# The last norm of a four-layer trunk: row sums by token, spread back by one product

**Profile.** One profiled execution on the slowest core, in us unless ns is written; L12 is line 12 of the kernel. 1 busy time (PEld: TensorE's weight loads), 2 busy tenths in 40 slices (PEclk: granted clock), 3 DMA queues, 4 the chain that ended last, 5 costly groups with the idle time before them and its releaser, 6 DMA issues.

```text
span 1876.2 us, 27736 instructions
## 1 busy us (share of the span) xinstructions
PE 1796.8 (96%) x9958; PEld 1742.8 (93%) x9958; DVE 1083.9 (58%) x1841; ACT 714.8 (38%) x1131; POOL 227.2 (12%) x279
## 2 busy tenths in 40 slices
PE   6988899999999899999999999999999888999997
PEld 5967799999999799999999999999999778999997
DVE  6865665554477755554466665554458666555533
ACT  3345343333359343333222333333323554333331
POOL 7000300001135400000100110000140003000011
PEclk8999999999999899999999999999999999999999
DMA  7410233334333333334334333333464112433341
GB/s 243 143 56 25 68 119 128 112 123 134 126 111 101 105 123 123 112 126 130 126 114 131 114 123 124 112 123 123 134 201 137 48 35 68 134 123 125 127 140 57
DMA packets 62818, 216.94 MB, mean 116 GB/s; under 512 B 7152, under 2 KB 8768, under 8 KB 62496
## 3 DMA queue, kind: packets, MB, share of 16 engines
q1 hardware_dynamic: 59040, 203.04, 32.7%
q0 software_dynamic: 3280, 12.12, 2.2%
q10 hardware_dynamic: 432, 0.91, 0.1%
HBM read 212.38 MB, written 3.66 MB: 115 GB/s over the span
## 4 chain that ended last, share of the span: by engine, by line
PE 80%; DVE 12%; ACT 5%; issue 3%; DMA 0%; DVEq 0%; ACTq 0%
PE bank L703 25%; PE bank L702 25%; PE bank L701 25%; DVE w_lo L1270 2%; ACT lg L1096 1%; DVE lg L1512 1%; ACT w_hi L1005 1%; DVE a_lo L1278 1%; ACT a_hi L1011 1%; DVE rinv L1519 1%; DVE b_lo L1526 1%; DVE x L1300 0%; DVE qq L1616 0%; DVE cv L1587 0%; DVE q_blk L1428 0%
## 5 line engine op out<-in xcount | busy, mean ns | idle before, releaser
L701 PE MATMUL bank<-a_hi,w_hi 128*128 128x400 f32 (+2 forms) x1936 | 678.6, 351 | 24.5 <-DVE a_lo L1278 14.2
L1270 DVE TENSOR_TENSOR w_lo<-raw,w_hi 128x1024 fp32r<-128x1024 f32 x382 | 491.4, 1289 | 317.7 <-ACT w_hi L1005 316.5
L702 PE MATMUL bank<-a_lo,w_hi 128*128 128x400 f32 (+2 forms) x1936 | 669.6, 346 | 0.0
L703 PE MATMUL bank<-a_hi,w_lo 128*128 128x400 f32 (+2 forms) x1936 | 669.0, 346 | 0.0
L1005 ACT ACTIVATE w_hi<-raw 128x1024 fp32r<-128x1024 f32 x382 | 400.2, 1053 | 342.3 <-PE bank L703 336.4
L701 PEld LDWEIGHTS bank<-a_hi,w_hi 128*128 128x128 f32 (+1 forms) x1936 | 365.0, 189 | 33.6 <-DVE a_lo L1278 20.3
L703 PEld LDWEIGHTS bank<-a_hi,w_lo 128*128 128x128 f32 (+1 forms) x1936 | 367.3, 190 | 1.0
L702 PEld LDWEIGHTS bank<-a_lo,w_hi 128*128 128x128 f32 (+1 forms) x1936 | 365.2, 189 | 2.9 <-issue 0.7
L703 PE MATMUL bank<-h_hi,w_lo 128*128 128x400 f32 (+1 forms) x704 | 241.5, 343 | 0.0
L702 PE MATMUL bank<-h_lo,w_hi 128*128 128x400 f32 (+1 forms) x704 | 241.3, 343 | 0.0
L701 PE MATMUL bank<-h_hi,w_hi 128*128 128x400 f32 (+1 forms) x704 | 240.9, 342 | 0.0
(11 more groups left out here) (234 smaller groups left out, 1772.9 us busy)
## 6 DMA issues: line engine op xcount, KB each, us to landing
raw<-in_w_all SPq DMA_DIRECT2D x382, 512.0 KB, 3.4
bias_p<-rel_scratch POOLq DMA_DIRECT2D x2, 2176.0 KB, 11.0
k_s<-in_ck_t POOLq DMA_DIRECT2D x4, 512.0 KB, 7.4
v_c<-in_cv POOLq DMA_DIRECT2D x2, 1024.0 KB, 15.7
out_y_t<-yg SPq DMA_DIRECT2D x4, 384.0 KB, 2.6
ki_s<-in_cki_t POOLq DMA_DIRECT2D x4, 256.0 KB, 5.2
x<-in_x_t ACTq DMA_DIRECT2D x2, 400.0 KB, 6.4
x<-in_x_t SPq DMA_DIRECT2D x2, 400.0 KB, 6.6
```

Source lines behind the costliest of these rows:

```text
L701: pe.matmul(out, wh, hi[:, kc, c0:T], start=(first and n == 0), stop=False)
L702: pe.matmul(out, wh, lo[:, kc, c0:T], start=False, stop=False)
L703: mm = pe.matmul(out, wl, hi[:, kc, c0:T], start=False, stop=(last and n == len(blocks) - 1))
L1270: nc.vector.tensor_tensor(w_lo[:, s, :], raw[:, s, :], w_hi[:, s, :].bitcast(F32), ALU.subtract).then_inc(lo_ready, 1)
```

**Old kernel.**

- median of 3 executions: 1876.96 us (1876.04 to 1877.17)
- the profiled execution: 1878.01 us, span 1876.2 us
- busy PE / DVE / ACT / POOL: 1796.8 / 1083.9 / 714.8 / 227.2 us
- matrix products of layers (L701, L702, L703) in the chain that ended last: 25% of the span each
- stores of y: 4, 384 KB each, 2.6 us from issue to landing

**Task.**

```python
def rmsnorm(x, g):
    xf = x.astype(jnp.float32)
    y = xf * lax.rsqrt(jnp.mean(xf * xf, axis=-1, keepdims=True) + RMS_EPS)
    return (y * g.astype(jnp.float32)).astype(x.dtype)

def trunk(x, ...):
    for l in range(DEPTH):
        x = x + mixer_l(rmsnorm(x, norm_mix[l]))
        x = x + swiglu(rmsnorm(x, norm_ffn[l]), f_wg[l], f_wu[l], f_wd[l])
    return rmsnorm(x, norm_final), ...
```

**Change tried.** The sums of squares are made with the tokens on partitions. For each of three blocks of 128 tokens (the meta tokens are left out) the squares are the stationary operand and eight columns of ones the moving one, so that a block's sums stand in one column. Root and reciprocal then act on 128 x 3 elements. DVE multiplies the identity by each block's column, which gives three diagonal matrices side by side in `up_s`, and one product with ones spreads the 384 values over all partitions into bank 5. All eight multiplications are on DVE and read that bank. The stores of chunks 0-1 and 4-5 stay on the queue of SyncE; those of 2-3 and 6-7 go to the queue of ScalarE.

```diff
--- before.py
+++ after.py
@@ -73,7 +73,6 @@
 
 
 SQ_POOL = 6
-Y_DVE = 6
 
 
 (P_NMIX, P_NFFN, P_NFIN, P_BY, P_BX, P_CW, P_CB, P_BR, P_BI, P_LAM, P_BO, P_CC) = (
@@ -250,6 +249,7 @@
         kiw = sb("kiw", [128, T])
         mask = [sb("mask_a", [128, KEYS_A], BF16), sb("mask_b", [128, KEYS_B], BF16),
                 sb("mask_s", [128, KEYS_S + PAD_S], BF16)]
+        fin = sb("fin", [128, 8])
         top8 = sb("top8", [128, 3, 8])
         w_tok = sb("w_tok", [128, 3, IH])
         rel_sb = sb("rel_sb", [16, 32])
@@ -383,7 +383,7 @@
         gained = sem("gained")
         part_sq = sem("part_sq")
         last_sq = sem("last_sq")
-        y_pool = sem("y_pool")
+        rows_out = sem("rows_out")
         y_ready = sem("y_ready")
 
         def width(item):
@@ -506,14 +506,10 @@
                 load_halves(w)
                 u = w + 8
             stretch(u, NU)
-            parts = [(0, 2), (2, 4), (4, Y_DVE), (Y_DVE, CH)]
-            for m, e in parts:
-                if e <= Y_DVE:
-                    sp.wait_ge(y_ready, e)
-                else:
-                    sp.wait_ge(y_pool, CH - Y_DVE)
-                sp.dma_start(y_t[:, m:e, :], yg[:, m:e, META:T]).then_inc(y_out, 16)
-            sp.wait_ge(y_out, 16 * len(parts))
+            for m in (0, 4):
+                sp.wait_ge(y_ready, m + 2)
+                sp.dma_start(y_t[:, m:m + 2, :], yg[:, m:m + 2, META:T]).then_inc(y_out, 16)
+            sp.wait_ge(y_out, 16 * 4)
 
 
         @block.gpsimd
@@ -676,10 +672,6 @@
                 for m in range(CH - (l == DEPTH - 1)):
                     squares(2 * l + 2, m, TILE0[l] + MIXT[l] + 44 + m)
 
-            pool.wait_ge(rstd_ready, 9)
-            pool.wait_ge(gained, CH)
-            for m in range(Y_DVE, CH):
-                pool.tensor_tensor(yg[:, m, META:T], yg[:, m, META:T], rstd[:, META:T], ALU.mult).then_inc(y_pool, 1)
             n_out = OUTS[DEPTH - 1]
             pool.wait_ge(out_sem, 16 * n_out)
 
@@ -983,9 +975,14 @@
             ffn(3)
 
             pe.wait_ge(acc_ready, acc_count(8, CH - 1))
-            pe.matmul(bank[4][:, 0:T], ones[:], sqsum[:], start=True, stop=False)
             pe.wait_ge(last_sq, 1)
-            pe.matmul(bank[4][:, 0:T], ones[:], gate_s[:], start=False, stop=True).then_inc(ss_done, 1)
+            for c in range(3):
+                for n, v in enumerate((sqsum, gate_s)):
+                    mm = pe.matmul(bank[4][:, 8 * c:8 * c + 8], v[:, META + 128 * c:META + 128 * c + 128], ones[:, 0:8],
+                                   start=(n == 0), stop=(n == 1))
+            mm.then_inc(ss_done, 1)
+            pe.wait_ge(last_sq, 2)
+            pe.matmul(bank[5][:, 0:T - META], ones[:], up_s[:, 0:T - META], start=True, stop=True).then_inc(rows_out, 1)
 
 
         @block.scalar
@@ -1248,7 +1245,11 @@
             ffn(2)
             attention(3, 1)
             ffn(3)
-            rms(8)
+            act.wait_ge(ss_done, 9)
+            nc.scalar.activation(fin[:, 0:3], bank[4][:, 0:24:8], ACT.Sqrt, bias=eps_c[:], scale=1.0 / D).then_inc(std_ready, 1)
+            for m in (2, 6):
+                act.wait_ge(y_ready, m + 2)
+                act.dma_start(y_t[:, m:m + 2, :], yg[:, m:m + 2, META:T]).then_inc(y_out, 16)
 
 
         @block.vector
@@ -1725,10 +1726,15 @@
             ffn(3)
             dve.wait_ge(evacuated, TILE0[3] + MIXT[3] + T_FFN)
             nc.vector.tensor_tensor(gate_s[:], x[:, CH - 1, :], x[:, CH - 1, :], ALU.mult).then_inc(last_sq, 1)
-            rms(8)
+            dve.wait_ge(std_ready, 9)
+            chain(nc.vector.reciprocal(fin[:, 4:7], fin[:, 0:3]))
+            by_token = lambda v: v.rearrange("p (t q) -> p t q", t=3)
+            nc.vector.tensor_tensor(by_token(up_s[:, 0:T - META]), ident.rearrange("p (o q) -> p o q", o=1).to_broadcast([128, 3, 128]),
+                                    fin[:, 4:7].rearrange("p (t o) -> p t o", o=1).to_broadcast([128, 3, 128]), ALU.mult).then_inc(last_sq, 1)
             dve.wait_ge(gained, CH)
-            for m in range(Y_DVE):
-                nc.vector.tensor_tensor(yg[:, m, META:T], yg[:, m, META:T], rstd[:, META:T], ALU.mult).then_inc(y_ready, 1)
+            dve.wait_ge(rows_out, 1)
+            for m in range(CH):
+                nc.vector.tensor_tensor(yg[:, m, META:T], yg[:, m, META:T], bank[5][:, 0:T - META], ALU.mult).then_inc(y_ready, 1)
```

**After the run.** The kernel needs nearly the same time, 0.31% less.

| | before | after |
|---|---|---|
| median | 1877.05 us (1875.55 to 1878.48, 8 runs) | 1871.09 us (1869.5 to 1872.77, 8 runs) |
| ratio to before | | 0.9969, 95% interval 0.9958 to 0.9979 |
| span of the profiled execution | 1876.2 us | 1870.6 us |

What follows compares the result with a forecast made beforehand. The prediction took TensorE to bound the kernel until 1862.1 us, unchanged; in the tail 0.5 us (norm) plus 1.0 (stores), some 1.5 us off 1876.96, gave 1875.4 us, between 1873.9 and 1877.3.

Steps and rivals of the forecast that it cites:

- everything up to 1862.1 us: Stretch before the last 14 us: TensorE bounds the kernel there and the change leaves it alone.
- The norm: Product's start to first multiplication in the tail: 4.3 us before, about 3.6 to 4.0 after, 0.3 to 0.7 saved.
- the short products: Twelve short matrix instructions replacing two in the norm's first product, all waiting for the last square: 1.5 to 2.0 us.
- root: Square root in the norm, now on three elements a partition: from 0.59 us to about 0.2, an estimate.
- reciprocal: Reciprocal in the norm, now on three elements a partition: from 2.65 us to 0.16.
- diagonal: New 384-wide DVE operation on the norm's path: 0.55 us.
- The spreading product: New product on the norm's path, after the diagonal: 0.9 us.
- the fallen clock: Strongest slower case: short instructions 0.3 us each, spreading product 1.8, products 5.4 in all, chain 2.2 us longer, 1878.2 us.
- The multiplications: Last multiplications, all eight on DVE at 0.55 us: 4.4 us against 4.5 for six, done about as long after their start.
- The stores: Output stores on two queues, pairs coming evenly every 1.1 us: about 1 us less behind the last multiplication.
- The tail as a whole: Last 14 us, a serial chain from the last chunk's square to four stores: 0.5 + 1.0, some 1.5 us shorter.

**Why the prediction was wrong.**

**The prediction took it that everything up to 1862.1 us, where TensorE sets the time, is left alone by the change: this step failed, and it holds the largest single part of the gain.** The forecast was 1875.4 us, between 1873.9 and 1877.3; measured were 1871.09 us against 1877.05, 6.0 us less. Of these the place of two buffers ahead of the tail gives 2.6 us in a kernel with nothing else changed (3.0 us by the pace of the products), and the tail itself, from the last addition to x until the end, 1.3 and 2.0 us in two profiles of the changed kernel. The new buffer `fin`, 32 bytes a partition, was allocated ahead of `h_hi` and `h_lo`, the moving operands of all down projections (the feed-forward part's last product), and brought their start from 32 bytes past a multiple of 64 to a multiple of 64. With that the mean distance between their products fell from 182.33 to 181.12 ns in three layers and from 175.35 to 173.35 ns in the last, 3.0 us over 4 x 528 products, on the engine that bounds the kernel. 32 unused bytes at this place in the old kernel alone took it from 1876.51 to 1873.92 us with the same distances; 64 bytes gave 1876.61 us; the changed kernel with `fin` laid behind the two buffers took 1874.36 us, its products back at 182.33 and 175.37 ns.

**The norm, forecast 0.3 to 0.7 us shorter: 0.2 us longer in one profile and 0.5 us shorter in another, and no gain that the times resolve.** Apart from the spreading product its parts were nearly as forecast: the short products 1.5 us (forecast 1.5 to 2.0), root 0.26, reciprocal 0.18, diagonal 0.56. The spreading product was put at 0.9 us. It took 1.65 us in the first profile, where the granted clock was 0.50, the lower of the two levels (1.2 GHz), after TensorE had done only waits and short products since the last projection; from the last addition to x to the first multiplication it was 5.70 us against 5.51 before. With `fin` laid behind the two buffers it took 1.65 us at 0.50 too. In a second profile of the changed kernel the clock was still at 1.00 when the product began, it took 0.94 us, and the stretch was 4.99 us: then the forecast holds. With two 400-column products laid around the short ones, it took 0.91 us at a clock of 1.00. The prediction had named the fallen clock, but as a way to a slower kernel, with every short instruction at 0.3 us; it was a cost of 0.7 us in one term. With the old norm and all the rest of the change the kernel took 1871.32 us, beside 1870.59 us for the changed one, with overlapping intervals (0.9965 to 0.9983 and 0.9962 to 0.9984 of before) and equal means. With standard errors of 0.5 and 0.8 us on these means, a gain of the size forecast is neither shown nor excluded.

The Trainium skill, "TensorE: Matmul & The Clock Gate", section "What's actually happening", says that the gate watches activity in a window that runs free of the kernel's start. By that the same program may catch the product at either level, and the two profiles of the changed kernel agree: 1.65 us at 0.50, 0.94 us when begun at 1.00.

**The multiplications, forecast at 4.4 us for eight, equal to the 4.5 for six: mis-sized, 3.80 us.** The term multiplied the length of one profile record, 0.55 us, by eight. Consecutive ones start 0.465 us apart ((3.80 - 0.54) / 7), because a record begins before the one ahead of it has ended. So giving all eight to DVE saved 0.7 us. The reason named was right: with GpSimd silent all run at 0.54 to 0.56 us, while two of the six before ran to 1.35 beside GpSimd's. With the old norm and both operands in SBUF the eight took 3.84 us, so reading one operand from PSUM is not the reason.

The Trainium skill, "SBUF — State Buffer", section "SBUF: two separate sides", says that a DVE operation with two SBUF inputs and a GpSimd operation that reads SBUF lock each other out of a shared pair of ports. The trace of the kernel before agrees: two records of DVE, 1.34 and 1.35 us, lie beside the two of GpSimd, and without those all are at 0.54 to 0.56 us.

**The stores, forecast about 1 us less behind the last multiplication: 0.8 us, right in kind and nearly in size.** From the last multiplication's end to the end of the span it is 4.1 us before and 3.2 us after; the stores are issued in step with the pairs.

The tail as a whole was forecast 1.5 us shorter and is 1.3 us shorter in the first profile, 2.0 us in the second. That 1.3 lies so near 1.5 is partly luck: the norm missed its saving by 0.7 us at the lower clock, and the multiplications, forecast to save nothing, saved 0.7. The sum was wrong mainly because it stopped at the tail.

**What stays open.** In the first pair of profiles 1.3 us more were gained between 1381 and 1511 us. In a second profile of the changed kernel the lead over the kernel before does not grow there but falls, from 1.6 us at 1343 to 1.1 us at 1597, so the 1.3 us are not a steady effect of the change. They go with the granted clock. In six of the eight profiles of this case it dips near 1505 us; the two where it does not (the changed kernel's first, and the one with the old norm and the rest of the change) gained 1.3 us from 1490 to 1511 us, counted in the kernel before, and the others between -0.4 and 0.1. A second such place lies near 627 us: from 433 to 901 us the four profiles whose clock is at 1.00 there gained 1.5 us more on the kernel before than the pace of their products explains, the other three nothing beyond it. One of the four is the kernel with 64 unused bytes, which is no faster than the kernel before in its median. Of these windows (window, length, busy us and instructions of TensorE, its weight loads, DVE, ScalarE and GpSimd, clock, DMA share, GB/s) the first two are the kernel before and the one with 64 bytes, the other two the kernel before and the changed one:

```profile
626.00:629.00 3.00, 2.85 (x9) 2.82 (x10) 1.45 (x4) 2.67 (x4) 1.42 (x3) 0.50 0.22 67
626.00:629.00 3.00, 3.00 (x18) 2.88 (x18) 1.45 (x3) 2.26 (x3) 1.16 (x2) 1.00 0.18 56
1503.00:1510.00 7.00, 4.92 (x26) 3.94 (x26) 4.04 (x20) 3.76 (x14) 0.00 (x0) 0.77 0.01 2
1503.00:1510.00 7.00, 4.89 (x36) 4.03 (x36) 4.11 (x21) 4.03 (x14) 0.00 (x0) 1.00 0.01 2
```

So profiles differ in steps of 1.3 and 1.5 us that go with the place of the clock's dips, and the step near 1505 us stands between two profiles of one and the same kernel. That such steps make up the scatter of the times is likely but not shown. By the medians the place (2.6 us) and the tail (2.2 us) leave 1.2 us of the 6.0 unexplained, which is no more than one such step.

Why the place counts is open too. Only three places, 32 bytes apart, were tried, and which of `h_hi` and `h_lo` counts was not. `a_hi` and `a_lo` start at a multiple of 64 bytes by their allocations, and their products are still 182.2 ns apart at 400 columns and 176.1 at 384, so a start at a multiple of 64 is not by itself enough for the faster pace.

**What to carry to other kernels.**

When a diff adds a buffer, look at what is allocated behind it: the place of two tensors read by some two thousand products, on the engine that sets the time, was worth as much here as the code that the change is about. Compare the two traces by the same instruction at several places before judging the part that was edited; here that showed at once that 4.3 of 5.6 us had been gained ahead of it. Then ask whether the lead grows with the count of like instructions (the 3.0 us of the down projections) or in one jump where the clock dipped (the 1.3 us): only the first came back in the second profile. A queue of like operations is sized by the distance between their starts, not by the length of one record.

**What was not expected of the hardware.**

- The place of a product's moving operand in SBUF changes its pace. For `h_hi` and `h_lo` (fp32r, 128 x 128 weights, 400 columns) it was 181.12 ns at the one place tried that is a multiple of 64 bytes, and 182.33 ns 32 bytes below it; with 384 columns 173.35 against 175.35 ns. The granted clock is 1.00 and TensorE is busy throughout in both.
- A move by 64 bytes is not quite nothing: 182.22 against 182.33 ns, in one profile.
- Twelve single-precision matrix instructions of 8 columns at a granted clock of 1.00 took 1.5 us; in two profiles the clock had fallen to 0.50 when the product behind them ran, in a third it was still at 1.00 when that product began.
